# One VectorE subtract per V weight tile in place of two, in a decoder step on one core

**Trace summary.** The page is one execution under the profiler, slowest core; times in us unless marked ns, Lnnn a source line. Parts: engine busy times, 40 slices in busy tenths (PEclk is TensorE's granted clock), DMA queues, the critical chain, the costliest instruction groups (busy, mean ns, idle before and its releaser), DMA issues. The chain is left out here.

```text
span 2452.1 us, 57523 instructions
## 1 busy us (share of the span) xinstructions
PE 2380.4 (97%) x19394; PEld 2368.6 (97%) x19394; DVE 1765.7 (72%) x3962; ACT 1401.6 (57%) x2994; POOL 1445.4 (59%) x1148
## 2 busy tenths in 40 slices
PE   6999999999999999999989999999999999999997
PEld 6999989999999999999989999899999999999997
DVE  6678432798888877776674983419978898777766
ACT  4765555455666655555547645545566666555554
POOL 6788777799877721110077877678988777111100
PEclk9999999999999999999999999999999999999999
DMA  5456654566666587776544575555666656878764
GB/s 180 141 163 177 178 177 133 165 185 195 211 208 206 189 275 246 268 250 196 174 151 151 155 184 159 166 154 170 187 214 206 206 206 211 261 247 267 244 185 157
DMA packets 144816, 477.96 MB, mean 195 GB/s; under 512 B 22208, under 2 KB 26688, under 8 KB 143936
## 3 DMA queue, kind: packets, MB, share of 16 engines
q1 hardware_dynamic: 125840, 406.06, 53.5%
q0 software_dynamic: 18432, 67.12, 8.2%
q10 hardware_dynamic: 432, 3.54, 0.4%
HBM read 470.43 MB, written 6.22 MB: 194 GB/s over the span
## 5 line engine op out<-in xcount | busy, mean ns | idle before, releaser
L638 POOL TENSOR_TENSOR w_low<-raw,w_high 128x512 fp32r<-128x512 f32 x986 | 1292.1, 1329 | 317.7 <-ACT w_high L984 211.9
L984 ACT ACTIVATE w_high<-raw 128x512 fp32r<-128x512 f32 x1234 | 774.2, 632 | 796.6 <-PE bank L744 432.9
L713 PE MATMUL bank<-xn_high,w_high 128*128 128x256 f32 (+1 forms) x3392 | 885.2, 291 | 7.9 <-ACT w_high L984 4.6
L714 PE MATMUL bank<-xn_low,w_high 128*128 128x256 f32 (+1 forms) x3392 | 874.7, 286 | 0.0
L713 PEld LDWEIGHTS bank<-xn_high,w_high 128*128 128x128 f32 x3392 | 639.1, 188 | 9.5 <-issue 8.2
L714 PEld LDWEIGHTS bank<-xn_low,w_high 128*128 128x128 f32 x3392 | 638.9, 188 | 0.2
L1786 DVE TENSOR_TENSOR w_low<-raw,w_high 128x512 fp32r<-128x512 f32 x512 | 356.4, 698 | 207.8 <-ACT w_high L984 199.7
L713 PE MATMUL bank<-c_hi,w_high 128*128 128x256 f32 x1984 | 488.0, 280 | 0.4 <-ACT w_high L984 0.4
L714 PE MATMUL bank<-c_lo,w_high 128*128 128x256 f32 x1984 | 487.9, 280 | 0.0
L744 PE MATMUL bank<-xn_high,w_low 128*128 128x288 f32 (+1 forms) x2368 | 393.7, 288 | 0.1
L713 PEld LDWEIGHTS bank<-c_hi,w_high 128*128 128x128 f32 x1984 | 373.1, 188 | 0.6 <-ACT w_high L984 0.6
(11 more groups left out here) (314 smaller groups left out, 3266.9 us busy)
## 6 DMA issues: line engine op xcount, KB each, us to landing
raw<-w_u SPq DMA_DIRECT2D x256, 512.0 KB, 3.6
raw<-w_v SPq DMA_DIRECT2D x256, 512.0 KB, 3.6
raw<-w_in_t SPq DMA_DIRECT2D x136, 512.0 KB, 3.6
raw<-w_q SPq DMA_DIRECT2D x32, 512.0 KB, 3.5
raw<-w_ab SPq DMA_DIRECT2D x32, 256.0 KB, 3.1
raw<-w_c SPq DMA_DIRECT2D x16, 512.0 KB, 3.7
raw<-w_out_t SPq DMA_DIRECT2D x16, 512.0 KB, 3.9
raw<-w_first SPq DMA_DIRECT2D x12, 512.0 KB, 3.6
```

The source lines that it names most:

```text
L638: nc.gpsimd.tensor_tensor(w_low[slot][:, :, :], raw[s][:, 4 * half:4 * half + 4, :], w_high[slot][:, :, :].bitcast(F32), ALU.subtract)\
L713: nc.tensor.matmul(out, high, moving[0], start=start, stop=False)
L714: nc.tensor.matmul(out, high, moving[1], start=False, stop=False)
L984: A(w_high[2 * (s % 2) + half][:, :, :], raw[s][:, 4 * half:4 * half + 4, :], ACT.Copy)\
```

**Starting point.**

| | before |
|---|---|
| median of 3 runs | 2459.04 us (2457.68 to 2460.91) |
| profiled execution | 2453.89 us, span 2452.1 us |
| mean granted TensorE clock | 0.995 of full speed |
| TensorE (PE) busy | 2380.4 us, 97% |
| VectorE (DVE) busy | 1765.7 us, 72% |
| ScalarE (ACT) busy | 1401.6 us, 57% |
| GpSimd (POOL) busy | 1445.4 us, 59% |
| V low parts on DVE (L1786, 128x512) | x512, 356.4 us, 698 ns each |

**Computes.**

```python
def peer_ffn(xn, wq, keys, u_tab, v_tab):
    ...
        q = (xb @ wq).reshape(blk, PEER_HEADS, 2, KEY_DIM)
        s = jnp.einsum('thcd,hcnd->thcn', q.astype(jnp.float32), keys.astype(jnp.float32))
        sv, si = lax.top_k(s, PEER_TOPK)
        ...
        expert = i1 * N_KEYS + i2
        gate = jax.nn.softmax(best, axis=-1)
        h = jnp.einsum('thkd,td->thk', u_tab[expert], xb)
        coef = (gate * jax.nn.gelu(h.astype(jnp.float32))).astype(xb.dtype)
        return jnp.einsum('thk,thkd->td', coef, v_tab[expert])
```

**Modification.** In the V stage the low part of a tile is made by one subtract of 128x1024, once both high halves are there, in place of two of 128x512 that each wait for their own high half. The semaphore then rises by two at once. For this the four half-tile slots become halves of two full tiles; their addresses stay what they were.

```diff
@@ -160,8 +160,10 @@
         xl = place("xn_low", o_x + KC * T, [KC, T], F32R)
         o_w = o_x + 2 * KC * T
         raw = [place(f"raw{s}", o_w + s * DM, [KC, P]) for s in range(RING)]
-        w_high = [place(f"w_high{s}", o_w + 4 * DM + s * 512, [4, P], F32R) for s in range(RING)]
-        w_low = [place(f"w_low{s}", o_w + 6 * DM + s * 512, [4, P], F32R) for s in range(RING)]
+        high_tile = [place(f"w_high{b}", o_w + 4 * DM + b * DM, [KC, P], F32R) for b in range(2)]
+        low_tile = [place(f"w_low{b}", o_w + 6 * DM + b * DM, [KC, P], F32R) for b in range(2)]
+        w_high = [high_tile[s // 2][:, s % 2 * 4:s % 2 * 4 + 4, :] for s in range(RING)]
+        w_low = [low_tile[s // 2][:, s % 2 * 4:s % 2 * 4 + 4, :] for s in range(RING)]
         cursor = [o_w + 8 * DM]
 
         def keep(name, shape, dt=F32):
@@ -1780,11 +1782,9 @@
 
                     def low_parts(t):
 
-                        for half in range(2):
-                            dve.wait_ge(high_done, 2 * (RING * FIRST["V"] + t) + half + 1)
-                            slot = 2 * (t % 2) + half
-                            V.tensor_tensor(w_low[slot][:, :, :], raw[t % RING][:, 4 * half:4 * half + 4, :],
-                                            w_high[slot][:, :, :].bitcast(F32), ALU.subtract).then_inc(low_v_done, 1)
+                        dve.wait_ge(high_done, 2 * (RING * FIRST["V"] + t) + 2)
+                        V.tensor_tensor(low_tile[t % 2][:, :, :], raw[t % RING][:, :, :],
+                                        high_tile[t % 2][:, :, :].bitcast(F32), ALU.subtract).then_inc(low_v_done, 2)
 
                     for i in range(RING):
                         low_activations(i, i)
```

**Estimate beforehand.** The prediction took TensorE to bound the V stage, with VectorE's saving off the path. It summed 0 us from the steady stage and about 0.3 us from its edges to no change: 2459.3 us, between 2456 and 2463.

**After the run.** The edit hardly moved the run time (+0.32%).

| | before | after |
|---|---|---|
| median | 2458.69 us (12 runs, 2453.45 to 2463.56) | 2466.57 us (12 runs, 2461.30 to 2469.91) |
| ratio | | 1.0032, 95% interval 1.0023 to 1.0040 |
| profiled execution | 2453.89 us, span 2452.1 us | 2466.3 us, span 2464.5 us |
| mean granted clock of the profiled run | 0.995 | 0.991 |

The change makes the kernel slower, by 7.9 us. The two traces lie 12.4 us apart, more than the medians: the one of before is near the fast end of its 12 runs, the one of after is at its median.

What follows compares the result with a forecast made beforehand.

Steps and rivals of the forecast that it cites:

- No change in the steady stage: Steady V stage: TensorE sets the time, a 128x1024 subtract takes about 1.24 us, about 1.6 us of slack remain; 0 us.
- VectorE's saving is worth nothing: V stage: 0.14 us less VectorE work per tile, some 37 us in 256 tiles, all of it off the path.
- 0.3 us from the edges: U-to-V turn and last tiles: later subtract delays a gate or residual sum about 0.5 us, at most four times; 0.3 summed.
- A ring of four tiles takes up a later load: V stage weight loads: the next load is released 0.55 us later, well inside a ring of four tiles.
- The way to a slower kernel that was named: V stage: long subtract takes 2.5 us, VectorE fills 3.3 us against TensorE's 2.8 per tile; about 120 us more, 2580 us.
- The chance of 0.04 for slower: Whole kernel: chance given to slower by over 0.2%; within 0.2% had 0.93, faster by over 0.2% had 0.03.

**Why the prediction was wrong.**

**The main cause.** The forecast was no change, 2459.3 us (2456 to 2463); the kernel went from 2458.7 to 2466.6 us. One subtract for a whole tile has to wait for the second high half, so work that stood behind it on VectorE comes later; that costs nothing in the steady stage, and costs where the V stage begins and ends, where TensorE and ScalarE soon wait for that work. With two subtracts put back for six tiles of 128 (the first two and the last four of each layer), and all others left long, the kernel took 2456.7 in place of 2466.6 us, against 2458.7 us before. Where one further tile was in halves already (tile 60, whose weights arrive late), the same six tiles took the kernel from 2460.3 to 2455.3 us. So the edges are worth 9.8 or 5.0 us, by what tile 60 does.

The direct part is seen in the traces: about 0.5 us at each start and 1.1 to 1.4 us at each end, some 3.5 us in two layers. A second part is TensorE's clock: its mean over the runs was 0.9914 with the change, 0.9934 with the six tiles in halves and 0.9930 to 0.9935 before; 0.0020 of 2466 us is 4.9 us at most. At the change of layer TensorE, having waited 0.65 us longer for the sum of squares, stayed at the lower of its two levels for 13.7 us in place of 10.2. With the 3.5 us that makes up to 8.4 of the 9.8 us. That the edges bring the lower clock about is inferred. For it: the mean clock was 0.9914 to 0.9919 in the three kernels with late edges, and 0.9930 to 0.9935 before and in the two with six or seven tiles in halves, those at the edges among them; the kernel whose tile 60 alone was long had 0.9923, with two low stretches at that tile. Against it: with only tile 60 in halves the clock at the change of layer was as before, and at the end of the program the low stretch was longer (15.3 us).

**What the edges leave unexplained.** A kernel with two short subtracts in every tile that both wait for the second high half lost 6.1 us at its edges by the trace, more than the changed kernel, at much the same mean clock (0.9918). Yet it took 2462.4 us, 4.2 us less than the changed kernel. So some 4 us of the changed kernel's loss go with the one long operation and not with the late start. Where they arise is not shown; tile 60 and the pace of the matmuls behind it, both below, are what differs in the traces.

**No change in the steady stage: right.** The prediction had TensorE as the bound, a subtract of about 1.24 us (measured 1.23) and 1.6 us of slack (measured 1.6). From the third V tile to the fifties the matmuls keep their times to 0.0 us, in both layers and in every kernel tried. Behind tile 60 their pace varied, as the last section tells.

**VectorE's saving is worth nothing: right for the change.** It was busy for 35 us less (37 forecast), and the kernel became slower.

**0.3 us from the edges: the step that failed.** The prediction saw that a later subtract can hold back a gate or a residual sum by 0.5 us, up to four times, gave 0 to 2 us, and then put 0.3 us in its sum. Measured are 3.4 to 3.6 us in the two traces of the changed kernel. It treated each edge as one delay with some slack behind. At the end of V there is a ring instead: residual sum, square, last high part, last low part pass through VectorE and ScalarE in program order, and both long subtracts there lie in it. It had also no term for the clock. The kernel with two short, late subtracts shows the same 0.5 us at the start and 2.4 to 2.6 us at the end, so at the edges it is the later start and not the length.

**A ring of four tiles takes up a later load: the tile it left out.** The prediction let the ring take up a load released 0.55 us later, and judged tile 60 like the others. Its weights come late in each layer, behind the load of the residual stream, and ScalarE waited 4.3 us for them in the first layer already before (5.3 us in a second trace). There TensorE waited 0.64 us for the low part in each of eight V stages traced with a long subtract at tile 60, and in none of eight traced with two that each wait for their own half. Against the kernel before that is hardly a loss: there TensorE waited up to 1.33 us for the high part at this tile, and with the change it did not. The tile's worth in time is not settled: putting only this tile back took 6.3 us off the changed kernel, making only this tile long cost 3.4 us (where the trace has also a lower clock and later weights at that tile), and with the edges in halves the difference was 1.5 us, each within 2 to 3 us.

**The way to a slower kernel that was named**, a long subtract of 2.5 us, did not happen. The chance of 0.04 for slower was too small: it was drawn from the steady stage, while two rows of the same trace (a gate product that ScalarE waits for, a DMA wait of 4.3 us) told of places without slack.

**The reference point.** The profiled run of before, 2453.9 us at clock 0.995, was a fast one of its kind (median 2458.7 us, mean clock of 35 later runs 0.993). A second trace of it gave 2452.8 us. Some of the 12.4 us between the first two traces is such scatter, in stages that the change does not touch: 3.2 us of it lie between the V stage of the first layer and the U stage of the second.

**Open.** Halves at the edges with long subtracts elsewhere made the kernel 0.1% faster than before (0.9990 and 0.9988, the intervals end at 0.9998 and 0.9997). With tile 60 in halves too, the stretch around it was some 1 us shorter over both layers than the mean of the two traces of before; with the edges alone in halves no stretch of the V stages shows a gain that recurs.

**What to carry to other kernels.**

Merging two operations that each wait for their own input moves the start of the first to the arrival of the last; ask what stands behind it in the engine's program, at the start and the end of the stage and at any tile that arrives late, not only in the steady state. Where the steady state has slack and the edges have none, merge inside and keep the halves at the edges: here that turned a ratio of 1.0032 to the kernel before into 0.9990. Look for rings between engines at the end of a stage, and for a DMA wait that happens once: each is a place where the slack of the other tiles does not count.

**What was not expected of the hardware.**

The spacing of back-to-back matmuls of 256 columns at full granted clock, with a weight load before each, took three values in the same V code: 117.3, 118.7 and 120.0 ns. It changed where TensorE had to restart or nearly so (at tile 60, within a window of some us) and then stayed to the end of the stage, about 1.8 us dearer at 118.7 and 3.7 us at 120.0. Of eight V stages with the long subtract at tile 60 five went on slower, of ten with two short ones two did; that is too few to say that the subtract brings it about. It differed between the layers of one run and between runs of one kernel, so one trace does not tell a kernel's pace. What sets it is open. The Trainium skill, "TensorE: Matmul & The Clock Gate", section "Back-to-back issue gap", gives N/2.4 + 2.5 ns as the gap of an isolated matmul of N columns; the estimate by it for 256 columns is 109.2 ns, and all three paces here lie above it.
